# A mixture-of-experts loop on one core: the loads of the counts ahead of the down products, and eight gather products inside the first turn

## The chip, the cores and the metric

The kernel runs on one core of a Trainium2 chip. The time is that of one execution on the device, in microseconds; the median of the runs is compared. Beside the timed runs there is one execution under the hardware profiler, and all rows below are of it.

## What is computed

One inference step of a one-layer decoder with a prompt of 256 tokens and 64 sample tokens (8 sequences of 8), 320 tokens in all, all in float32, D = 1024. First a mixer (retention and mLSTM heads), then a mixture of experts, which is what the change touches:

```
logits = x @ w_router + b_router
top_vals, top_idx = top_k(logits, 4);  gates = softmax(top_vals)
for each expert e of 32, over the tokens xe that chose it:
    hu   = xe @ w_up[e] + b_up[e]                 # 1024 -> 2048
    gate = min(hu[:, :1024], 7);  lin = clip(hu[:, 1024:], -7, 7)
    y    = ((lin + 1) * gate * sigmoid(1.702 * gate)) @ w_down[e] + b_down[e]
    out[token] += weight * y
```

The weights of the experts are 8 MB (up) and 4 MB (down) each, 32 times, and every byte of them is read once.

## The kernel before, in words

Each engine runs a program of its own, and semaphores order them. Behind the mixer the normalised rows of the tokens are split into three bfloat16 parts (`h2p`, parts 0 to 2, in three tiles of 128, 128 and 64 tokens), so that a product with a 0/1 matrix `P` gathers an expert's tokens exactly. `part0`, `part1` and `part2` are the semaphores that count finished tiles of each part. ScalarE makes parts 0 and 1, VectorE makes part 2 (L2107). The last tile of part 2 is the last piece of `h2p` that is made.

`gather_first` (L986 to L1000) runs ahead of the loop: for each part and tile it waits for that piece and adds eight products into two PSUM banks; behind the last it counts up `gathered`, and ScalarE and VectorE copy the banks to `xg`, the up products' stationary operand. Then TensorE waits for `counts_ready` (the numbers of tokens of the experts, which VectorE writes as integers, L2278) and enters the loop over the experts, `pe.Fori(0, NE)` (L1212), which calls `expert(e)`:

- down products of expert `e - 2`, if `e >= 2` (`BEHIND`), in the version for its size (`by_size`: 32, 64, 96 or 128 rows; two compares and branches, L303, L304, L310). The size comes from `count_two_back` (L1206), a load of one number from SBUF into a register of TensorE's sequencer. The first products are the bias (L1077), the others are L1095.
- two more such loads, `count_at(e + 1)` and `count_at(e + 2)` (L1210): the size of this expert and of the next.
- up products of expert `e` (L1049, bias L1053), in four pieces of two chunks of 128 rows; each piece of `w_up` is waited for (`piece_in`) and given back (`piece_done`).
- the gather of the next expert (L1009), the scatter of an earlier expert's result in three tiles (L1105), turning the activations (L1059) and the gate weights (L1113). In turns 0 and 1, which have nothing to scatter, some filling products stand there (L518).

The compares, branches, register operations and loads are instructions of TensorE's sequencer; the views list them as PEldq. The sequencer goes through its program in order and hands the products to the array, which may be behind it.

SyncE brings the weights: four pieces of `w_up` of 2 MB (L435) and four of `w_down` of 1 MB (L440) for each turn, each into the place of the same piece of an earlier expert as soon as `piece_done` says that it is free. There is room for the up weights of one expert and the down weights of one, and the issue order is fixed: four up pieces of `e`, then four down pieces of `e - 1`.

In this input the experts' sizes differ: turn 0's up products are the 96 version, turns 1 and 2 the 32 version, turn 3 the 96 version, and so on; turn 17 has the only 128.

Of the kernel before, what the change touches and what calls it, by code (L numbers as in the profile page):

```python
# [14 lines left out]
KD = D // 128  # L15
SEQ, NSEQ, TS = 256, 8, 8
NTOK = SEQ + NSEQ * TS
NT = 3
# [67 lines left out]
def build(nc, a):  # L86
# [6 lines left out]
    with ctx:  # L93
# [3 lines left out]
        psum = ctx.enter_context(nc.psum_tensor("psum", [128, 8, 512], F32))  # L97
# [12 lines left out]
        def at_bf(off, *shape):  # L110

            n = int(np.prod(shape))
            v = mem[:, off:off + n // 2].bitcast(BF)
            if len(shape) == 1:
                return v
            names = "abcd"[:len(shape)]
            return v.rearrange(f"p ({' '.join(names)}) -> p {' '.join(names)}",
                               **{k: s for k, s in zip(names, shape)})
# [22 lines left out]
        def K(name, *shape):  # L141
            v = tabs[name]
            return at(const_off[name], *(shape or (v.shape[1],)))
# [5 lines left out]
        P = at_bf(cT_off, NT, 128); bsel = at_bf(cT_off + 192, 128)  # L149
# [55 lines left out]
        h2p = at_bf(o, 3, NT, D); o += 3072  # L205
# [62 lines left out]
        def S(name):  # L268

            if name not in sems:  # L270
                sems[name] = ctx.enter_context(nc.semaphore(name))
            return sems[name]
# [21 lines left out]
        def dealt(k):  # L294

            return slice(256 * (k // 2) + k % 2, 256 * (k // 2) + 256, 2)
# [78 lines left out]
        def tok(t):  # L375
            return slice(128 * t, 128 * t + ROWS[t])
# [132 lines left out]
        def _(pe):  # L509
# [17 lines left out]
            for k in range(KD):  # L527
                last = pe.transpose(psum[:, 0, 32 * k:32 * k + 9], crow[0:9, 128 * k:128 * k + 128], ident[0:9, 0:9])
# [103 lines left out]
            for k in range(KD):  # L632
                last = pe.transpose(psum[:, q % BANKS, 32 * k:32 * k + 32], prow[0:32, 128 * k:128 * k + 128],
                                    ident[0:32, 0:32])
# [11 lines left out]
            for n in range(4, 16):  # L646
# [7 lines left out]
                if name.startswith("mqk"):  # L654

                    for m in range(4):
                        q = Q[f"{name}_{m}"]
                        bank_free(q)
                        for k in range(KD):
                            if n == 4 and m == 0:  # L660
                                pe.wait_ge(S("h_ready"), k + 1)
                            last = pe.matmul(psum[:, q % BANKS, 0:NTOK], w[:, k, 128 * m:128 * m + 128], hT[:, k, :],  # L662
                                             start=(k == 0), stop=(k == KD - 1))
# [6 lines left out]
                else:  # L670

                    for t in range(NT):
# [6 lines left out]
                        for k in range(KD):  # L679
                            if t < 2:  # L680
                                last = pe.matmul(psum[:, q % BANKS, :], hT[:, k, tok(t)], w[:, k, :],  # L681
                                                 start=(k == 0), stop=(k == KD - 1))
                            else:
                                for u in range(2):
                                    last = pe.matmul(psum[64 * u:64 * u + 64, q % BANKS, 0:256], hT[:, k, tok(t)],  # L685
                                                     w[:, k, 256 * u:256 * u + 256], start=(k == 0),
                                                     stop=(k == KD - 1))
# [8 lines left out]
                if name == "mqk1":  # L696
# [5 lines left out]
                    for k in range(KD):  # L702
                        g = k % 4
                        last = pe.matmul(psum[32 * g:32 * g + 32, q % BANKS, 0:NTOK], wg[:, k, :], hT[:, k, :],
                                         start=(k < 4), stop=(k >= 4))
# [4 lines left out]
                    for t in range(NT):  # L710
                        last = pe.matmul(psum[0:ROWS[t], q % BANKS, 8 * t:8 * t + 8], lgTm[:, tok(t)],
                                         K("fold")[:, 0:8], start=True, stop=True)
                    last.then_inc(S("projected"), 1)
                if name == "mv":

                    pe.wait_ge(S("qk_ready"), 1)
                    for t in range(NT):
                        q = Q[f"km{t}"]
                        bank_free(q)
                        for h in range(H):  # L720
                            last = pe.transpose(psum[0:ROWS[t], q % BANKS, 128 * h:128 * h + 128],
                                                qkT[:, H + h, tok(t)], ident)
                        last.then_inc(S("projected"), 1)
                    pe.wait_ge(S("cbuf_ready"), 1)
                    for u in range(2):
                        q = Q[f"conv{u}"]
                        bank_free(q)
                        for k in range(4):
                            last = pe.transpose(psum[0:27, q % BANKS, 128 * k:128 * k + 128], cbuf[:, 4 * u + k, :], ident)
# [3 lines left out]
                if name == "rv":  # L733

                    for h in range(2 * H):
# [4 lines left out]
                        for t in range(NT):  # L740
                            last = pe.transpose(psum[:, q % BANKS, tok(t)],
                                                src[0:ROWS[t], t, 128 * (h % H):128 * (h % H) + 128],
                                                ident[0:ROWS[t], 0:ROWS[t]])
# [208 lines left out]
            for j in range(4):  # L952
                last = pe.transpose(psum[:, 3, 128 * j:128 * j + 128], modr_late[:, j, :], ident)
# [32 lines left out]
            def gather_first():  # L986

                pe.wait_ge(S("h2p_zero"), 1)
                pe.wait_ge(S("P_ready"), 1)
                for b in range(2):  # L990
                    pe.matmul(psum[:, 4 + b, :], h2p[64:128, 0, 2, 0:128], h2p[64:128, 0, 2, 0:512],
                              start=True, stop=False)
                for part in range(3):
                    for t in range(NT):
                        pe.wait_ge(S(f"part{part}"), t + 1)
                        for k in range(KD):
                            last = pe.matmul(psum[:, 4 + k // 4, 128 * (k % 4):128 * (k % 4) + 128],
                                             h2p[:, part, t, dealt(k)], P[:, t, :],
                                             start=False, stop=(part == 2 and t == NT - 1 and k % 4 == 3))
                last.then_inc(S("gathered"), 1)  # L1000

            def gather(i, count, turned, e=None):

# [111 lines left out]

            def expert(e):

                with pe.If(e >= BEHIND):
                    by_size(pe, count_two_back(e), lambda slots: down(e - 2, slots))
                with pe.Else():  # L1120
                    pe.nop()
                count, count_next = count_at(e + 1), count_at(e + 2)
                by_size(pe, count, lambda slots: up(e, e, slots))
                gather(e + 1, count_next, e + 1, e)

                pe.wait_ge(S("gate_ready"), e + 1)
                pe.wait_ge(S("lin_clipped"), e + 1)
                with pe.If(e >= BEHIND):
                    pe.wait_ge(S("y_copied"), e + 1)
                    scatter(e, 0)  # L1130
                    scatter(e, 1)
                with pe.Else():
                    pe.nop().then_inc(S("scattered"), 1)
                    pe.nop().then_inc(S("scattered"), 1)
                    with pe.If(e < 1):
                        fill(14, 6)
                    with pe.Else():
                        fill(3, 6)
                pe.wait_ge(S("xg_ready"), e + 3)
                by_size(pe, count, lambda slots: turn_activations(e, slots))  # L1140
                pe.wait_ge(S("added"), 3 * e + 1 + CLEARED)
                turn_weights(e, 2)
                with pe.If(e >= BEHIND):
                    scatter(e, 2)
                with pe.Else():
                    pe.nop().then_inc(S("scattered"), 1)
# [61 lines left out]
            def count_at(i):  # L1208
                where = slice(i, i + 1) if isinstance(i, int) else bass.ds(i, 1)
                return pe.value_load(counts_i[0:1, where], min_val=0, max_val=NTOK)  # L1210

            with pe.Fori(0, NE) as e:  # L1212
                expert(e)
# [1149 lines left out]
```

## Time and profile before

| | |
|---|---|
| median of 3 runs | 1293.07 us (1290.18 to 1297.4) |
| the profiled execution | 1288.86 us |
| its span, first to last instruction | 1287.1 us |
| mean granted clock of TensorE | 0.976 |
| TensorE busy | 1158.1 us, 90% of the span |
| VectorE, ScalarE, GpSimd busy | 29%, 14%, 6% |
| moved by DMA | 467.36 MB, mean 363 GB/s |
| the loop's first up product, its last | 320.8 us, about 1247 us |

The busy share of TensorE counts pipelined products whose ends are modelled, so it says little on what could be saved. More is read from the chain of work that ended last (which engine each stretch of the span hung on), from the DMA view of a stretch, and, for the sequencer's instructions, from the view of one source line. A line of that view has the engine, the operation, the count, then the shortest, middle and longest duration in ns, and the first and the last start in us.

### The profile page before, as it was taken

How to read it: one execution, taken by the hardware profiler on the slowest of the kernel's cores; microseconds unless marked ns; L12 is line 12 of the kernel's file. 1: busy time of each engine (PE TensorE's matmuls, PEld its weight loads, DVE VectorE, ACT ScalarE, POOL GpSimd, SP SyncE). 2: the span in 40 equal slices, each digit the busy share in tenths (PEclk: the TensorE clock that was granted, in tenths of full speed). 3: DMA queues.
4: the chain of work that ended last, by engine and by line, in shares of the span. 5: the costliest groups of instructions: out<-in, count | busy, mean ns of one | idle time of the engine just before them, and what ended most of it. 6: DMA issues, size and time to landing. Idle time of an engine off the chain costs nothing.

```text
span 1287.1 us, 23335 instructions
## 1 busy us (share of the span) xinstructions
PE 1158.1 (90%) x8688; PEld 567.6 (44%) x8691; DVE 376.0 (29%) x819; ACT 182.4 (14%) x357; POOL 71.1 (6%) x178
## 2 busy tenths in 40 slices
PE   5999999997889999998999998999777988888887
PEld 4655447544334445443455444444322334343332
DVE  0164214847211221331222122132211221221226
ACT  3112232213001100111101100010100000011001
POOL 1010000531000000000000000000000000000001
PEclk9999999998989999999999999999988999998999
DMA  9944635883689999999999999999999999999993
GB/s 367 362 157 170 243 132 197 254 319 139 257 339 407 397 427 424 428 425 427 427 425 427 424 425 426 425 410 427 426 427 427 426 426 427 424 425 426 427 425 150
DMA packets 62481, 467.36 MB, mean 363 GB/s; under 512 B 6538, under 2 KB 24910, under 8 KB 26730
## 3 DMA queue, kind: packets, MB, share of 16 engines
q1 hardware_dynamic: 59770, 461.86, 87.3%
q10 hardware_dynamic: 2288, 4.37, 1.1%
q0 software_dynamic: 384, 0.59, 0.2%
q8 instruction: 28, 0.46, 0.1%
q14 instruction: 11, 0.09, 0.0%
HBM read 459.78 MB, written 6.42 MB: 362 GB/s over the span
## 4 chain that ended last, share of the span: by engine, by line
PE 57%; DMA 36%; DVE 3%; issue 2%; ACT 1%; POOL 0%; SPq 0%; ACTq 0%; POOLq 0%; DVEq 0%
DMA mem<-in_w_up 34%; PE psum L1049 20%; PE psum L1095 9%; PE psum L681 6%; PE psum L1105 5%; PE psum L662 3%; PE psum L1009 3%; PE psum L868 2%; DMA mem<-in_mod_chunks 2%; PE psum L685 2%; PE psum L537 1%; PE psum L872 1%; PE psum L1113 1%; PE psum L1059 1%; PE psum L1053 1%
## 5 line engine op out<-in xcount | busy, mean ns | idle before, releaser
L1049 PE MATMUL psum<-mem 128*32 128x512 f32 (+2 forms) x2432 | 397.0, 622 | 77.7 <-DMA mem<-in_w_up 69.4
L1049 PEld LDWEIGHTS psum<-mem 128*32 128x32 f32 (+2 forms) x2432 | 136.0, 123 | 331.0 <-issue 192.9
L1095 PE MATMUL psum<-mem 128*32 128x512 f32 (+3 forms) x1024 | 208.6, 595 | 0.0
L2190 DVE TENSOR_SCALAR mem<-psum 128x256 f32<-128x256 f32 (+3 forms) x32 | 19.2, 602 | 545.0 <-PE psum L1053 545.0
L1105 PE MATMUL psum<-mem 128*128 128x512 f32 x360 | 143.1, 608 | 3.3 <-DVE mem L2191 2.2
L1095 PEld LDWEIGHTS psum<-mem 128*32 128x32 f32 (+3 forms) x1024 | 94.2, 128 | 87.8 <-issue 59.9
L2223 DVE TENSOR_TENSOR mem<-mem,psum 128x1024 f32<-128x1024 f32 (+1 forms) x90 | 94.1, 1045 | 94.4 <-PE psum L1105 94.4
L681 PE MATMUL psum<-mem 128*128 128x512 f32 x192 | 84.2, 595 | 0.0
L1498 ACT ACTIVATE mem<-mem 128x256 f32<-128x256 f32 (+3 forms) x32 | 17.9, 561 | 451.5 <-DVE mem L2190 451.5
L1009 PEld LDWEIGHTS psum<-mem 128*128 128x128 bf16 x2232 | 73.3, 98 | 18.1 <-issue 17.9
L1009 PE MATMUL psum<-mem 128*128 128x64 bf16 (+1 forms) x2232 | 77.0, 195 | 0.0
L1105 PEld LDWEIGHTS psum<-mem 128*128 128x128 f32 x360 | 49.0, 171 | 52.0 <-issue 47.5
L1718 POOL CAST mem<-mem 128x128 bf16 (+1 forms) x33 | 10.9, 330 | 937.7 <-PE psum L1095 894.1
L681 PEld LDWEIGHTS psum<-mem 128*128 128x128 f32 x192 | 36.0, 190 | 43.7 <-issue 43.6
L2161 DVE TENSOR_SCALAR mem<-mem 128x128 bf16<-128x128 f32 (+1 forms) x99 | 22.2, 281 | 69.3 <-issue 69.2
L1514 ACT COPY mem<-psum 128x256 f32<-128x256 f32 (+2 forms) x29 | 14.1, 485 | 183.9 <-PE psum L1095 183.9
L662 PE MATMUL psum<-mem 128*128 128x320 f32 x128 | 36.7, 448 | 2.0 <-DVE mem L1778 2.0
L1248 ACT COPY mem<-psum 128x320 f32<-128x320 f32 (+9 forms) x65 | 25.0, 395 | 95.1 <-PE psum L681 68.1
L1520 ACT COPY mem<-psum 128x320 f32<-128x320 f32 x32 | 13.7, 428 | 155.0 <-PE psum L1105 148.2
L537 PE MATMUL psum<-mem 128*32 128x128 f32 x768 | 25.1, 286 | 7.4 <-DMA mem<-in_mod_chunks 6.5
L662 PEld LDWEIGHTS psum<-mem 128*128 128x128 f32 x128 | 25.0, 196 | 13.1 <-DMA mem<-in_in_chunks 2.1
L1531 ACT COPY mem<-psum 128x1024 f32<-128x1024 f32 x30 | 30.5, 1018 | 0.0
(276 smaller groups left out, 799.6 us busy)
## 6 DMA issues: line engine op xcount, KB each, us to landing
mem<-in_w_up SPq DMA_DIRECT2D x128, 2048.0 KB, 22.0
mem<-in_w_down SPq DMA_DIRECT2D x128, 1024.0 KB, 16.0
mem<-in_mod_chunks SPq DMA_DIRECT2D x12, 2048.0 KB, 12.5
mem<-in_in_chunks SPq DMA_DIRECT2D x8, 2048.0 KB, 10.1
mem<-in_out_chunks SPq DMA_DIRECT2D x2, 2048.0 KB, 9.9
mem<-in_x_prompt ACTq DMA_DIRECT2D x2, 1024.0 KB, 7.1
mem<-in_state_ret SPq DMA_DIRECT2D x4, 512.0 KB, 8.7
mem<-in_state_mlstm_c SPq DMA_DIRECT2D x4, 512.0 KB, 7.8
```

The lines of the kernel that those rows point to most:

```text
L537: last = pe.matmul(psum[32 * t:32 * t + 32, bank, 0:128], cT[:, k, :], w[:, k, 128 * t:128 * t + 128], start=(k == 0), stop=False)
L662: last = pe.matmul(psum[:, q % BANKS, 0:NTOK], w[:, k, 128 * m:128 * m + 128], hT[:, k, :], start=(k == 0), stop=(k == KD - 1))
L681: last = pe.matmul(psum[:, q % BANKS, :], hT[:, k, tok(t)], w[:, k, :], start=(k == 0), stop=(k == KD - 1))
L685: last = pe.matmul(psum[64 * u:64 * u + 64, q % BANKS, 0:256], hT[:, k, tok(t)], w[:, k, 256 * u:256 * u + 256], start=(k == 0), stop=(k = ...
L868: last = pe.matmul(psum[:, 6 + u, :], hT[:, k, tok(t)], w[:, k, :], start=(k == 0), stop=(k == KD - 1))
L1009: last = pe.matmul(psum[:, 4 + k // 4, 128 * (k % 4):128 * (k % 4) + slots], h2p[:, part, t, dealt(k)], P[:, t, 0:slots], start=(part == 0 ...
L1049: last = pe.matmul(out, xg[:, 2 * c + h, cols], moving, start=(c + h == 0), stop=False)
L1095: last[c] = pe.matmul(psum[slots * q:slots * q + slots, first + u, :], turned, place(c, 2, D)[:, piece % 2, 512 * u:512 * u + 512], start= ...
L1105: last = pe.matmul(out, G[:, tok(t)], yd[:, u, :], start=True, stop=True)
L1248: act.copy(*pairs[-1]).then_inc(S("evacuated"), 1)
L1531: act.copy(yd.rearrange("p u n -> p (u n)"), flat(6, D)).then_inc(S("y_copied"), 1)
L2223: TT(v, v, src, ALU.add).then_inc(S("added"), 1)
```

## The change

In `expert(e)` the two loads of L1210 move from behind the down products to the start of the turn. `gather_first` leaves out its last eight products, those of part 2 and tile 2, and the signal behind them. They are issued inside the loop, in the branch that a turn without down products takes, and there only where `e < 1`; they wait for `part2` as before and count up `gathered`. So TensorE waits for `counts_ready`, enters the loop, loads both counts and compares twice ahead of these eight products. The numbers of products, loads and transfers stay as they are.

```diff
                 for part in range(3):
                     for t in range(NT):
-                        pe.wait_ge(S(f"part{part}"), t + 1)
-                        for k in range(KD):
-                            last = pe.matmul(psum[:, 4 + k // 4, 128 * (k % 4):128 * (k % 4) + 128],
-                                             h2p[:, part, t, dealt(k)], P[:, t, :],
-                                             start=False, stop=(part == 2 and t == NT - 1 and k % 4 == 3))
-                last.then_inc(S("gathered"), 1)
+                        if part < 2 or t < NT - 1:
+                            gather_part(part, t)
+
+            def gather_part(part, t):
+
+                pe.wait_ge(S(f"part{part}"), t + 1)
+                for k in range(KD):
+                    last = pe.matmul(psum[:, 4 + k // 4, 128 * (k % 4):128 * (k % 4) + 128],
+                                     h2p[:, part, t, dealt(k)], P[:, t, :],
+                                     start=False, stop=(part == 2 and t == NT - 1 and k % 4 == 3))
+                return last
...
             def expert(e):
 
+                count, count_next = count_at(e + 1), count_at(e + 2)
                 with pe.If(e >= BEHIND):
                     by_size(pe, count_two_back(e), lambda slots: down(e - 2, slots))
                 with pe.Else():
-                    pe.nop()
-                count, count_next = count_at(e + 1), count_at(e + 2)
+                    with pe.If(e < 1):
+                        gather_part(2, NT - 1).then_inc(S("gathered"), 1)
+                    with pe.Else():
+                        pe.nop()
                 by_size(pe, count, lambda slots: up(e, e, slots))
                 gather(e + 1, count_next, e + 1, e)
```

## Rows read from the trace of the kernel before

**Rows 1.** The page: the chain that ended last, by engine.
```profile
PE 57%; DMA 36%; DVE 3%; issue 2%; ACT 1%; POOL 0%; SPq 0%; ACTq 0%; POOLq 0%; DVEq 0%
```

**Rows 2.** The DMA view of 360 to 1240 us: packets, then queues.
```profile
DMA packets 33915, 372.42 MB, mean 423 GB/s; under 512 B 3760, under 2 KB 3760, under 8 KB 3760
...
q1 hardware_dynamic: 33913, 372.41, 100.4%
q14 instruction: 2, 0.02, 0.0%
```

**Rows 3.** The chain in order of time, turn 3: start us, us, what.
```profile
403.86 0.07 issue
403.93 0.38 PE psum L1077
...
407.96 0.03 issue
```

**Rows 4.** The same chain: pieces of it that are transfers.
```profile
541.15 21.85 DMA mem<-in_w_up
...
596.21 25.83 DMA mem<-in_w_up
...
773.08 26.12 DMA mem<-in_w_up
...
893.16 24.86 DMA mem<-in_w_up
```

**Rows 5.** Source lines L1210 and L303 in turn 3 (404 to 409 us).
```profile
L1210 PEldq FUSED_REGOPS  x4: 46/101/151, 405.7 to 406.9; - x4
L1210 PEldq TENSOR_LOAD <-mem x2: 299/301/303, 405.8 to 406.6; - x2
...
L303 PEldq COMPARE_BRANCH  x1: 215/215/215, 407.2 to 407.2; - x1
```

**Rows 6.** Source lines L1075 (turns 3 and 4) and L1077 (turn 4).
```profile
L1075 PEldq EVENT_SEMAPHORE  x1: 51/51/51, 403.8 to 403.8; - x1
...
L1075 PEldq EVENT_SEMAPHORE  x1: 51/51/51, 437.0 to 437.0; - x1
...
L1077 PE MATMUL psum<-mem x2: 382/386/390, 437.5 to 437.7; 128*32 128x512 bf16 x2
```

**Rows 7.** Turn 0, 315 to 324 us: timeline rows, and sequencer lines L1212, L1210, L303.
```profile
315.31 1.21 DVE L2107 TENSOR_TENSOR mem<-mem 64x1024 bf16<-64x1024 f32 x1
...
316.57 0.62 PE L997 MATMUL psum<-mem 128*128 128x128 bf16 x8 [0.21 <-DVE mem L2107]
...
L1212 PEldq MOVE  x2: 38/38/39, 316.6 to 316.7; - x2
...
L1210 PEldq FUSED_REGOPS  x4: 51/103/160, 317.2 to 318.7; - x4
...
L303 PEldq COMPARE_BRANCH  x1: 1142/1142/1142, 319.0 to 319.0; - x1
...
320.77 1.06 PE L1049 MATMUL psum<-mem 128*32 128x512 f32 x1 [3.57 <-issue]
...
323.50 21.88 PE L1049 MATMUL psum<-mem 128*32 128x512 f32 x188 [1.68 <-issue]
```

**Rows 8.** Single issues at 441.7, 478.3, 713.3, 856.6: KB, us from issue to landing.
```profile
mem<-in_w_down SPq DMA_DIRECT2D x1, 1024.0 KB, 4.8
...
mem<-in_w_down SPq DMA_DIRECT2D x1, 1024.0 KB, 5.2
...
mem<-in_w_down SPq DMA_DIRECT2D x1, 1024.0 KB, 7.3
...
mem<-in_w_down SPq DMA_DIRECT2D x1, 1024.0 KB, 4.9
```

**Rows 9.** Turn 2: timeline row, then busy time, clock (last but two), DMA, GB/s.
```profile
371.43 1.06 PE L1077 MATMUL psum<-mem 128*96 128x512 bf16 x2 [1.72 <-issue]
...
371.00:374.30 3.30, 2.87 (x5) 1.35 (x6) 0.32 (x2) 0.00 (x0) 0.00 (x0) 0.50 1.07 454
```

## The prediction

> **What bounds the kernel now.** I read the chain that ended last first, by engine [rows 1]. It is 57% TensorE and 36% DMA, so neither bounds all of the span, and a cost in TensorE's loop has to be asked for turn by turn. The DMA view from 360 to 1240 us [rows 2] shows what the whole loop hangs on: 372 MB of weights at a mean of 423 GB/s, the engines full. It stands empty only where it waits for a slot that TensorE frees late. So the end of the kernel moves by exactly as much as the stream of weights stands empty longer, and TensorE's own delay counts only there.
>
> The chain in order of time says who leads. Up to 541 us it runs through TensorE alone, one turn like the next: tile 2's scatter (L1105), the first down product (L1077), down products (L1095), up products (L1049); rows 3 cut two joints out of one of them [rows 3]. At 541.15 it passes for the first time to the transfer of `w_up`, again at 596.21 and 773.08, and from 893.16 on it stays there to the last turn [rows 4]. In such turns TensorE waits for pieces of `w_up`, and any lag that it carries is gone. I count turns by `e`: turns 0 to 7 are led by TensorE, then turns 11 to 14 (after 630 us, large experts), then 17 and 18 (up to 870 us). In the other turns the stream leads.
>
> **The moved loads, turns 2 and later.** Nothing is added or taken from the loads: they stood between down and up, they now stand ahead of `count_two_back`. Their price as the sequencer's records have it: the two loads of L1210 begin at 405.7, the branch behind them at 407.2 [rows 5], so 1.5 us for both; the load itself is 0.30 us of each, register operations and the assertion are the rest. Where they stand now they cost nearly nothing: the down products were issued ahead, and up follows down by 0.03 us in the chain [rows 3]. I give the move at most 0.1 us back there.
>
> At the head of a turn there is nothing to hide them. In turn 3 the sequencer comes to the last wait ahead of down (L1075) at 403.8, and the first down product starts at 403.93, with the scatter done at 403.86 [rows 3, 6]: the sequencer is as late as the array. Another 1.5 us there is 1.5 us of empty array. In turn 4 the wait is passed at 437.0 and L1077 starts at 437.5 [rows 6]: the scatter covers 0.4 us, and 1.1 us is left. So 1.1 to 1.5 us for each turn; I take 1.5 and 1.1 in the turns that I read and 1.3 elsewhere. Queued behind the loads are down, up, the next gather and all that follow on TensorE; the transfers wait for `piece_done` of down and up, SyncE passes them in order.
>
> The Trainium skill ("TensorE: Matmul & The Clock Gate", § Architectural detail) says that TensorE's queue takes 64 entries. By that rule two loads would be hidden wherever products are queued, and the sum would be some 1 us; at the head of a turn the queue holds four scatter products, and the rows above show that their cover is used up. That rule is the rival "hidden" below.
>
> **The eight products of the first gather, turn 0.** They keep their number and their half microsecond. VectorE hands over the second of the three pieces of `part2` at 315.3, where its last operation begins, and the third at 316.5, where that ends; the sequencer gets past the gather to L1212 at 316.6 [rows 7]. Without the last eight it can get there at about 315.4, so 1.2 us earlier, and read the counts (written ahead of both by L2278) while `part2` is still made. That is the gain. Against it: it reads both counts (1.8 us here, 317.2 to 319.0) and compares twice before the eight products, so they start at about 318.0 and not at 316.57 and end at 318.6. Now 3.6 us lie between their end and the first up product at 320.77, so the copy to `xg` between them doesn't set its time. What sets it is odd: the branch of L303 takes 1142 ns there, against 215 in turn 3, and behind one single up product TensorE sits idle 1.68 us until 323.50 [rows 5, 7]. I read that as code that isn't there yet when the sequencer jumps; it came 3.0 us after the jump over the down products (317.2 to 320.2). With the loads ahead of that jump it is made at 315.4 + 0.2 + 1.8 + 0.4 = 317.8 or so, 0.7 us later than now, and both stalls follow. If it doesn't hang on the jump, turn 0 gains up to 1.2 us; if the sequencer leaves the gather no earlier, it loses 1.5. I take +0.7. Turn 1 does the same work in another order and one compare more: +0.2, between 0 and 0.3.
>
> The Trainium skill ("Runtime: NRT & Kernel Launch", § Instruction fetch mechanics) says that a taken branch to code outside the buffer waits for a DMA, and that TensorE's buffer is 128 KiB, 2048 instructions. The first agrees with the long branch of L303; the second makes a rival, below.
>
> **The sum.** The view of the transfers' landings says where the stream was empty: a piece of `w_down` lands 4.8 us after its issue where nothing is ahead of it, and later by what is (for the issues at 441.7, 478.3, 713.3 and 856.6 us) [rows 8].
> - Turns 0 to 4: 0.7 + 0.2 + 1.5 + 1.4 + 1.1 = 4.9 us. The issues at 441.7 land in 4.8: the stream was empty, all of it counts.
> - Turn 5: 1.3 more; landing 5.2, so 0.4 of cover: +0.9. Turns 6 to 10: behind it the queue is longer than the lag, and the stream takes over at 541: nothing.
> - Turns 11 to 13: 3 x 1.3 = 3.9; the last piece at 713.3 lands in 7.3, cover 2.5: +1.4.
> - Turns 17 and 18: 2 x 1.3 - 0.1 = 2.5; at 856.6 landing 4.9, cover 0.1: +2.4.
> - From 893 us on the stream leads in every turn: nothing.
>
> Together +9.6 us. The profiled execution took 1288.86 us (span 1287.1), so 1298.5 for such a one; the median of the runs shown is 4.2 us higher, and on it 1302.7, say 1302.5. In slower executions the stream is slower and covers more, so the sum is rather an upper middle: 1 us less per stretch gives 7, full price with the worst turn 0 gives 12.
>
> **The rivals.** *Hidden* (0.17): the sequencer runs ahead at the head of the turn more than I think, or the stream covers it. Only turns 0 and 1 are left, +0.9, 1294; half hidden 1297. For it: in the array's rows down and up lie without a gap. Against: the 0.1 us between L1075 and L1077. *Not slower* (0.05): the loads run while `part2` is awaited and turn 0 gains the full 1.2 us, the head of a turn costs nothing, 0.1 us comes back behind down: 1291.8. It decides if L1077 of turns 2 to 4 doesn't move against the scatter ahead of it. *Clock* (0.08): the gap at a turn's head grows from 0.1 to 1.6 us. Such a gap (1.72 us ahead of 371.4) stood before a stretch at a granted clock of 0.50, the 1.2 GHz level [rows 9]. If it falls for 3.3 us in the turns that TensorE leads, each loses up to 1.7 us more: with half of some nine such turns falling, 7 us, 1309. *Code refetched* (0.04): the loop grows by some 20 instructions. Now no code is fetched for TensorE between 360 and 1240 us: only the weights' queue and two small packets of another [rows 2]. If it no longer fits, a stall of 3.0 us as in turn 0 comes in every turn, and in the 12 turns led by TensorE it is 36 us on top: 1339. By the skill's 2048 instructions that is where it would tip; no row shows the loop's size. What is left (0.66) is the forecast, 1299 to 1306.
>
> **The numbers.** Below 0.5%, 6.5 us, a change of this kernel can hardly be told from none. Slower by more: the forecast but for its lowest part (0.61), clock and refetch: 0.73. Within: 0.25. Faster by more: 0.02, for what I don't see. The range 1295 to 1310 takes in the forecast, the clock's case and half of *hidden*; it leaves out *not slower*, the refetch and the rest of *hidden*.
>
> **What would show it.** In the profile after: two loads of L1210's kind ahead of that of L1206 in each turn, and 1.1 to 1.5 us of idle TensorE ahead of L1077 ("issue") in turns 2 and later; the first up product of turn 0 at 321.5, and the run of up products from 324.2; the four issues of `w_down` now at 441.7 at about 446.6; new slices under 420 GB/s near 480 and 715 us; the chain's share of "issue" up from 2% to about 3%. The forecast is wrong if the gap ahead of L1077 stays at 0.1, if it appears but the stream's gaps don't grow, or if TensorE's clock or its code rows show turns that are longer by more than 1.5 us.

## The result and the profile after

| | before | after |
|---|---|---|
| median | 1290.18 us (1289.13 to 1297.4, 5 runs) | 1301.86 us (1299.84 to 1305.44, 5 runs) |
| ratio, 95% interval | | 1.0086 [1.0066, 1.0107] |
| profiled execution | 1288.86 us | 1301.33 us |
| its span, mean granted clock | 1287.1 us, 0.976 | 1299.5 us, 0.978 |
| chain: PE, DMA, issue | 57%, 36%, 2% | 62%, 30%, 4% |

The change costs some 11 us, 0.86% (11.7 us between the two medians). Forecast were 9.6 us and with them 1302.5: the sign and the range held, and the mechanism is the one forecast, with several of its sizes off. That the time itself is met within 0.7 us is luck: the forecast started from a median of 1293.07 us, and over all five runs it is 1290.18, while the forecast cost is 1.5 to 2 us too small.

In the kernel after, TensorE's lines stand 5 lower (L1077 is L1082, L1095 is L1100, L1105 is L1110, L1049 is L1054, L997 is L1002), the loads of L1210 are L1218, that of L1206 is L1214, and the loop's start is L1220. L303 keeps its number.

The page of the kernel after: the chain by engine, and the group of the first down products.

```profile
PE 62%; DMA 30%; issue 4%; DVE 2%; ACT 1%; POOL 0%; SPq 0%; POOLq 0%; ACTq 0%; DVEq 0%
...
L1082 PE MATMUL psum<-mem 128*32 128x512 bf16 (+3 forms) x63 | 19.3, 387 | 45.0 <-issue 45.0
```

The idle time ahead of the first down products is 45.0 us over 30 turns, 1.5 each, and nothing that the profile shows ended it ("issue"): the sequencer was late. The next two views, of turn 3, tell why: first the source line of the moved loads (403 to 406 us), then that of `count_two_back`.

```profile
L1218 PEldq TENSOR_LOAD <-mem x2: 299/306/312, 403.7 to 404.5; - x2
...
L1214 PEldq TENSOR_LOAD <-mem x1: 308/308/308, 405.3 to 405.3; - x1
```

Two loads with their register operations fill the time from 403.7 to 405, and only then comes the third, which alone stood there before. The chain in order of time of the kernel after, turns 3 and 4:

```profile
403.82 1.01 PE psum L1110 x4
404.83 1.56 issue
406.39 0.38 PE psum L1082
406.77 3.65 PE psum L1100 x30
...
439.74 1.03 issue
440.77 0.38 PE psum L1082
```

Against [rows 3] the 0.07 us between scatter and down has become 1.56; in turn 4, where the scatter covers part of the loads, it is 1.03. These are the 1.5 and 1.1 of the forecast.

Where 45 us of idle array become 11 us of kernel is seen in the grouped lines of two stretches of the kernel after: first 380 to 900 us, then 870 to 1262.

```profile
L1082 PE MATMUL psum<-mem 128*32 128x512 bf16 (+3 forms) x33 | 9.9, 379 | 24.3 <-issue 24.3
...
L1082 PE MATMUL psum<-mem 128*32 128x512 bf16 (+2 forms) x25 | 7.5, 378 | 19.5 <-issue 19.5
```

(The two stretches share 30 us and with them one gap of 2 us.) The late stretch has 19.5 us of them, and they cost next to nothing: the stream of weights leads there. Its lag shows in the chain's transfers of `w_up`; kernel after:

```profile
600.92 25.74 DMA mem<-in_w_up
...
779.69 26.70 DMA mem<-in_w_up
...
906.60 23.50 DMA mem<-in_w_up
```

Their ends, 626.7, 806.4 and 930.1, answer to 622.0, 799.2 and 918.0 before [rows 4]: the stream is 4.6, 7.2 and 12.1 us late. From there to the end of the span (12.4 us longer) next to nothing is added. The pieces of `w_down` of [rows 8] are issued at 445.0, 482.9, 721.6 and 868.8 us in the kernel after. The landings of the second and the third (the first and the last are 4.8 too):

```profile
mem<-in_w_down SPq DMA_DIRECT2D x1, 1024.0 KB, 5.6
...
mem<-in_w_down SPq DMA_DIRECT2D x1, 1024.0 KB, 4.8
```

At 721.6 the 2.5 us of queue that stood ahead of that piece before (7.3 - 4.8) are spent: the stream has run dry. Turn 0 in the timeline of the kernel after, and its branch in the source line of L303:

```profile
317.71 0.62 PE L1002 MATMUL psum<-mem 128*128 128x128 bf16 x8 [1.51 <-issue]
324.35 3.98 PE L1054 MATMUL psum<-mem 128*32 128x512 f32 x20 [6.02 <-issue]
```

```profile
L303 PEldq COMPARE_BRANCH  x1: 2977/2977/2977, 318.0 to 318.0; - x1
```

The eight products start at 317.71, where the forecast had 318.0. The branch takes 2.98 us instead of 1.14, and the run of up products starts at 324.35 instead of 323.50 [rows 7]. The DMA view has packets of the instruction queue q8, 16 KB each, at 317.8, 320.9 and 324.6 us before and at 318.2, 321.8 and 325.5 after. The second one ends at 322.25 and 323.02, and the run of up products starts 1.25 and 1.33 us behind that end. That fits the forecast's reading, that turn 0 waits for code.

### The profile page after: what moved, and what is told of

Read it like the earlier page. It is cut to its first block, busy times and chain, and to the rows that moved or that the text cites. A ratio compares the mean times of both kernels' runs of the same rounds, so it can differ in the third digit from the quotient of the medians.

```text
span 1299.5 us, 23306 instructions
## 1 busy us (share of the span) xinstructions
PE 1150.4 (89%) x8688; PEld 572.2 (44%) x8691; DVE 375.9 (29%) x819; ACT 182.5 (14%) x357; POOL 70.1 (5%) x178
## 4 chain that ended last, share of the span: by engine, by line
PE 62%; DMA 30%; issue 4%; DVE 2%; ACT 1%; POOL 0%; SPq 0%; POOLq 0%; ACTq 0%; DVEq 0%
DMA mem<-in_w_up 28%; PE psum L1054 21%; PE psum L1100 10%; PE psum L681 6%; PE psum L1110 6%; PE psum L1014 3%; PE psum L662 3%; PE psum L868 2%; PE psum L685 2%; DMA mem<-in_in_chunks 1%; PE psum L537 1%; DMA mem<-in_mod_chunks 1%; PE psum L1082 1%; PE psum L1118 1%; PE psum L1064 1%
## 5 line engine op out<-in xcount | busy, mean ns | idle before, releaser
L1054 PE MATMUL psum<-mem 128*32 128x512 f32 (+2 forms) x2432 | 388.7, 612 | 56.4 <-DMA mem<-in_w_up 49.5
L1054 PEld LDWEIGHTS psum<-mem 128*32 128x32 f32 (+2 forms) x2432 | 140.8, 122 | 292.7 <-issue 208.4
L1100 PE MATMUL psum<-mem 128*32 128x512 f32 (+3 forms) x1024 | 205.9, 595 | 0.0
L1110 PE MATMUL psum<-mem 128*128 128x512 f32 x360 | 143.1, 608 | 3.0 <-DVE mem L2199 2.2
L1100 PEld LDWEIGHTS psum<-mem 128*32 128x32 f32 (+3 forms) x1024 | 90.5, 128 | 90.7 <-issue 81.4
L1110 PEld LDWEIGHTS psum<-mem 128*128 128x128 f32 x360 | 49.0, 171 | 51.7 <-issue 46.4
L1082 PE MATMUL psum<-mem 128*32 128x512 bf16 (+3 forms) x63 | 19.3, 387 | 45.0 <-issue 45.0
L681 PEld LDWEIGHTS psum<-mem 128*128 128x128 f32 x192 | 36.0, 190 | 43.7 <-issue 43.6
L1082 PEld LDWEIGHTS psum<-mem 128*32 128x32 bf16 (+3 forms) x64 | 4.4, 103 | 70.2 <-issue 70.0
## 6 DMA issues: line engine op xcount, KB each, us to landing
mem<-in_mod_chunks SPq DMA_DIRECT2D x12, 2048.0 KB, 12.5
```

The source lines that it names most:

```text
L1054: last = pe.matmul(out, xg[:, 2 * c + h, cols], moving, start=(c + h == 0), stop=False)
L1082: pe.matmul(psum[0:slots, first + u, :], bsel_down[:, 0:slots], bparts[:, 2 * D + 512 * u:2 * D + 512 * u + 512], start=True, stop=False)
L1100: last[c] = pe.matmul(psum[slots * q:slots * q + slots, first + u, :], turned, place(c, 2, D)[:, piece % 2, 512 * u:512 * u + 512], start= ...
L1110: last = pe.matmul(out, G[:, tok(t)], yd[:, u, :], start=True, stop=True)
```

## Experiments

Ratios are to the kernel before, with their 95% intervals, each kernel beside runs of the one before on the same chip (its medians there 1290.4 to 1291.4 us). "Lag" is how much later than before the last issue of `w_down` in a turn is in the trace.

### The two parts of the change, each alone

The loads alone:

```diff
             def expert(e):
 
+                count, count_next = count_at(e + 1), count_at(e + 2)
                 with pe.If(e >= BEHIND):
...
-                count, count_next = count_at(e + 1), count_at(e + 2)
```

> Only the two loads move ahead of the down products; the first gather stays whole ahead of the loop. Theory (the loads are serial work of the sequencer at the head of a turn, the stream of weights covers them in the turns that it leads): 1.1 to 1.5 us of idle TensorE ahead of the first down product in every turn, and the time goes up by 13 us (11 to 15), about 1 us more than with the whole change, because in turn 0 the jump over the down products, and with it the fetch of the code behind it, now comes 1.8 us later without the head start of 1.2 us. Rival (the cost sits in the moved gather products): less than 3 us. Rival (both parts are independent and the gather costs 0.7 to 1): 11 us.

Measured: 1303.65 us (1300.8 to 1309.78, 6 runs), 1.0092 [1.0059, 1.0124]. In turns 3 and 4 the gap ahead of L1077 is 1.56 and 1.03 us, as in the changed kernel.

The eight products alone: `gather_first` and the branch of `e < 1` as in the diff of the change, the loads stay behind the down products.

> Only the last eight gather products move into the first turn; the loads stay behind the down products. Theory: the sequencer leaves the gather 1.2 us earlier and jumps at once, so the code behind the jump arrives about 1.2 us earlier, the up products of turn 0 run from about 322.3 instead of 323.5, and the kernel gets 1.2 us (0 to 2) faster; no idle time ahead of the first down product. Rival (the gather part costs what turn 0 lost in the whole change): 1 us slower. Rival (turn 0 hangs on the data, not on the code): no change, up products from 323.5.

Measured: 1293.0 us (1289.11 to 1296.5, 12 runs), 1.0010 [0.9991, 1.0029]. In turn 0 the run of up products comes 5.8 us after the end of `part2`, against 7.0 before and 8.0 in the changed kernel; with the loads alone it is 8.7. So that part gains 1.2 us at its place, as argued, and the loads cost 1.7 there; the sum is 0.5, where both together measure 1.0. In both of these kernels, too, the run starts 1.3 us behind the end of the second packet of q8 that follows `part2`. In the time the gain isn't seen: it is smaller than the interval, and the profiled execution has a longer stretch at a granted clock of 0.50 in turn 2 (372.3 to 379 us) than the one before.

What follows: the loads make the whole loss.

### The dose: one load ahead, and four

```diff
             def expert(e):
 
+                count = count_at(e + 1)
                 with pe.If(e >= BEHIND):
...
-                count, count_next = count_at(e + 1), count_at(e + 2)
+                count_next = count_at(e + 2)
```

> Only the load of this turn's count moves ahead of the down products (0.75 us instead of 1.5), the gather stays whole. Theory with cover by the stream: the head of a turn loses 0.35 to 0.75 us, turns 0 to 4 sum up to 2.5 to 3 us, turns 11 to 13 lose less than the 2.5 us that the stream has in reserve there and cost nothing, turns 17 and 18 cost 1: together 4 us (2.5 to 5.5), less than half of the loads alone. Rival (cost in proportion to the loads, no cover): 6.5 us or half of the loads alone.

Measured: 1297.08 us (1293.56 to 1304.51, 12 runs), 1.0042 [1.0023, 1.0061]. The timeline of that kernel, turns 3 and 4:

```profile
407.18 0.38 PE L1077 MATMUL psum<-mem 128*32 128x512 bf16 x1 [0.74 <-issue]
...
440.79 0.38 PE L1077 MATMUL psum<-mem 128*32 128x512 bf16 x1 [0.26 <-issue]
```

One load is 0.8 us of gap less than two (1.56 - 0.74, 1.03 - 0.26). The time, half of the whole loss, doesn't tell apart the two expectations: the interval holds both.

Four, by two unused loads more in the changed kernel:

```diff
             def expert(e):
 
+                count_at(e + 1)
+                count_at(e + 2)
                 count, count_next = count_at(e + 1), count_at(e + 2)
```

> The changed kernel, with two loads of counts more, unused, at the head of every turn: four there in place of two. Theory (the stream's cover at the joints is spent by the first two loads, so the next two count in full in the turns that TensorE leads, some 12 of them at 1.5 us): 12 to 20 us on top of the changed kernel, 1314 to 1322; lag of w_down against the kernel before about 8 to 9 us at turn 4 (3.3 with two loads) and 10 to 12 us after turn 10 (4.6 with two). Rival (the cost of a head gap is mostly its side effect on the clock or the code, which is there once): 3 us or less on top, 1302 to 1305.

Measured: 1337.65 us (1335.17 to 1339.75, 5 runs), 1.0358 [1.0336, 1.0380]. That is 36 us on top of the change, against 12 to 20 expected; the lag is 17.3 us at turn 4 and 31.6 at turn 10, of which 2.5 us stood ahead of the loop already (the end of `part2` in that execution). The theory has only half of it. The chain of that kernel, turns 3 and 4:

```profile
413.10 2.83 issue
415.93 0.58 PE psum L1082
416.51 4.96 PE psum L1100 x30
...
450.80 2.33 issue
453.13 0.59 PE psum L1082
453.72 5.13 PE psum L1100 x30
```

The gap is 1.3 us longer than after the change, as it should be. But the same 30 down products take 4.96 and 5.13 us, against 3.65 in the changed kernel. The windows of the down products tell why: kernel with four loads (415.9 to 419.3 and 453.2 to 456.6), then the changed kernel (406.4 to 409.8); the granted clock is the last but two.

```profile
415.90:419.30 3.40, 3.37 (x21) 1.71 (x25) 1.48 (x6) 0.00 (x0) 0.00 (x0) 0.54 0.97 405
...
453.20:456.60 3.40, 3.40 (x18) 1.60 (x21) 1.52 (x6) 0.00 (x0) 0.00 (x0) 0.51 0.00 0
```

```profile
406.40:409.80 3.40, 3.40 (x33) 1.92 (x37) 1.48 (x6) 0.00 (x0) 0.00 (x0) 1.00 1.02 439
```

Behind the longer gap TensorE gets 1.2 GHz for 3.4 us. Between 400 and 860 us the chain has 13 such heads, and behind 12 of them the granted clock fell; the down products there are 1.3 to 1.7 us longer. So 13 x 1.3 + 12 x 1.6 = 36 us, and 35.8 were measured. That the two meet so closely is in part chance: the sum leaves out some 5 us of turns 1 and 2, where gaps and products are longer as well, and it takes nothing off for the turns in which the stream covers a part. The size of the two terms, about half the loss each, stands. It is the rival *clock* of the prediction, with the mechanism that it named: not in the changed kernel, but one step further on.

Counted over all of turns 3 to 31 and not over the chain alone, the gaps are 2.23 to 3.09 us, and the clock fell behind 23 of 29 of them; behind those of 3.09 and 2.95 us (turns 19 and 16) it didn't.

### The place: two unused loads more, late or early

The kernel before, with two loads more at the head of the turn, once in turns 19 to 31, where the stream leads, and once in turns 0 to 18:

```diff
             def expert(e):
 
+                with pe.If(e >= 19):
+                    count_at(e + 1)
+                    count_at(e + 2)
+                with pe.Else():
+                    pe.nop()
```

> The kernel before with two more loads at the head of the turn, whose values nobody uses, in turns 19 to 31 alone (the stream of weights leads there); in the other turns one more compare and branch stands at the head. Theory (TensorE's delay counts only where the stream stands empty for it): 13 x 1.5 = 20 us of added sequencer work cost nothing, the compares cost 0.1 to 0.2 us in some twelve turns: 0 to 3 us in all. Rival (every turn pays): 15 to 20 us.

Measured: 1293.21 us (1289.19 to 1298.32, 12 runs), 1.0020 [1.0000, 1.0041]. The grouped lines of that kernel, 870 to 1262 us:

```profile
L1077 PE MATMUL psum<-mem 128*32 128x512 bf16 (+2 forms) x27 | 8.9, 407 | 25.2 <-issue 25.2
```

25.2 us of empty array there (1.8 before) make at most 5 us of time and perhaps none; a price wherever the gap stands is refuted. Behind five of these gaps (1.71 to 2.46 us) the clock fell as well, and the same 5 us hold that too.

With `e < 19` in place of `e >= 19`:

> The kernel before, with two loads of counts more, whose values nobody uses, at the head of turns 0 to 18; the loads of the kernel stay behind the down products. It is the other half of the run with the same two loads in turns 19 to 31, which measured 1.002. Theory (a load at the head of a turn costs its 0.75 us in the turns that TensorE leads, 2 to 8, 11 to 14 and 16 to 18, less the stream's cover at each joint): about what the loads alone, moved, cost, 10 to 14 us, 1301 to 1305, with 1.1 to 1.6 us of idle array ahead of the first down product in turns 2 to 18 and 0.1 in turns 19 and later. Rival (what costs is that the loads are gone from behind the down products, so that up follows down worse, or that the compare of the size comes too soon behind its load): then loads that are merely added cost nothing, 1290 to 1293.

Measured: 1315.26 us (1311.97 to 1320.68, 5 runs), 1.0179 [1.0157, 1.0201]: 23 us (24.9 between the medians). The rival, that added loads cost nothing, falls; the theory's size is half of what came. The chain of that kernel, turns 3 and 4:

```profile
413.84 1.97 issue
415.81 0.56 PE psum L1077
416.37 5.16 PE psum L1095 x30
...
450.84 1.44 issue
452.28 0.38 PE psum L1077
452.66 3.65 PE psum L1095 x30
```

The added compare and branch make each gap 0.4 us longer than in the changed kernel (1.97 and 1.44 against 1.56 and 1.03), and behind four of the 12 heads between 400 and 860 us the clock is low: 12 us as for the loads alone, 12 x 0.4 = 5, 4 x 1.6 = 6, together 23. This is an account and no proof: the profiled execution, from which the four are counted, is the slowest of the five (1320.68 us). The gap's length doesn't decide by itself: behind gaps of 1.83, 1.88, 1.97 and 2.10 us it fell, behind others of 1.86, 2.00 and 2.07 it didn't. In the changed kernel the gaps of turns 3 to 17 are 1.03 to 1.67 us, and it fell behind none. It can, behind such a gap: with the loads alone it did once, in turn 26, behind 1.65 us.

### The rival of the code

Filling products in a branch that is never taken, behind the loads of the kernel before, so that the loop grows and does nothing else:

```diff
                 count, count_next = count_at(e + 1), count_at(e + 2)
+                with pe.If(count >= NTOK):
+                    fill(8, 6)
+                with pe.Else():
+                    pe.nop()
```

> The kernel before with 8 filling products (some 20 instructions) in a branch of the loop behind the two loads that no turn takes: its size grows by as much as in the change. Theory (the change's growth of the loop costs nothing): no code packet between turn 1 and the loop's end, 0 to 1 us slower for one compare and jump. Rival (refetched code): packets of code in every turn and 20 us or more.

Measured: 1292.81 us (1289.92 to 1296.32, 10 runs), 1.0009 [0.9990, 1.0028]. From 360 to 1240 us the DMA view shows the weights' queue and one packet of q14, as after the change (two of q14 before), and none of q8: growth by some 20 instructions costs nothing that the time shows. With `fill(32, 6)` in place of `fill(8, 6)`:

> The same with 32 filling products that no turn runs, some 70 instructions more than the kernel before. Seven packets of 16 KB are fetched from the loop's entry to turn 1 and none then; if the loop nearly fills what TensorE can hold (eight such blocks), 70 more instructions cross into a ninth, and packets come in every turn with stalls of up to 3 us each: 10 to 100 us slower. If there is room left: 0 to 1 us.

Measured: 1808.81 us (1800.95 to 1811.48, 4 runs), 1.3995 [1.3939, 1.4050]. The page of that kernel: the queue of instructions q8 and the chain by engine; below, the branch of L303 in all turns from 403 to 1740 us, and from the waits the largest of the array itself.

```profile
q8 instruction: 307, 5.03, 1.3%
...
PE 70%; issue 26%; DVE 2%; ACT 1%; DMA 1%; POOL 0%; SPq 0%; POOLq 0%; ACTq 0%; DVEq 0%
```

```profile
L303 PEldq COMPARE_BRANCH  x166: 67/176/7845, 403.8 to 1738.1; - x166
```

```profile
PE psum L1077 <- issue: 207.1, 30, 10.9
PE psum L1009 <- issue: 135.0, 30, 6.0
PE psum L1105 <- issue: 71.8, 27, 8.2
```

Before and after the change q8 has 28 packets in the whole execution and none between 360 and 1240 us; here it has 307, of which 169 lie between 360 and 1240, some nine for each turn. So code of the loop is fetched anew in every turn, and the array stands in front of the down products, the gather and the scatter; a branch of L303 takes up to 7.8 us, where before none from 400 us on takes more than 0.22. The price is 16 us a turn (517 / 32). Not all of it is waiting: the mean granted clock is 0.844 instead of 0.976, and TensorE is busy for 1301.0 us instead of 1158.1 with the same products. The rival was real, and the changed kernel stays on the good side of it. Its price was argued far too low: 3.0 us per turn in the twelve that TensorE leads, where it is 16 in all 32, with several packets a turn instead of one and TensorE leading everywhere (DMA has 1% of the chain).

### Another place for the down products

If what costs is a sequencer that has too much to read at the head of a turn, then down should stand behind work that is queued. Down products of `e - 1` at the end of the turn, their count read behind the up products; the call behind the loop for the last but one expert goes:

```diff
-                with pe.If(e >= BEHIND):
-                    by_size(pe, count_two_back(e), lambda slots: down(e - 2, slots))
-                with pe.Else():
-                    pe.nop()
                 count, count_next = count_at(e + 1), count_at(e + 2)
                 by_size(pe, count, lambda slots: up(e, e, slots))
+                count_down = count_at(e)
...
+                with pe.If(e >= BEHIND - 1):
+                    by_size(pe, count_down, lambda slots: down(e - 1, slots))
+                with pe.Else():
+                    pe.nop()
```

> A version meant to beat both: the loop is turned by a quarter, so that down products of expert e - 1 end turn e instead of those of e - 2 beginning it, in the same place of TensorE's order. The loop's first code is then the loads and the up products, and in turn 0 nothing is jumped over. The count for down is loaded behind the up products are issued. Theory (turn 0 hangs on the fetch of the code behind the jump): from the end of part2 to the run of up products 3 to 4.5 us instead of 7.0, with one stall of code left instead of two; the loads behind down stay hidden but for 0.5 us in turns with 32 rows; together 3 us (1 to 5) faster than before, 1288. Rival (the two stalls of turn 0 are not code but the sequencer's own work): 0 to 0.5 us faster, run of up products still 6.5 us or more behind part2.

Measured: 1289.37 us (1285.37 to 1294.37, 12 runs), 0.9978 [0.9955, 1.0000]. Its timeline in turn 0, then its branch there, then its chain in turn 4:

```profile
319.64 6.92 PE L1049 MATMUL psum<-mem 128*32 128x512 f32 x52 [1.65 <-DVE mem L2282]
```

```profile
L303 PEldq COMPARE_BRANCH  x1: 374/374/374, 318.7 to 318.7; - x1
```

```profile
435.62 1.01 PE psum L1105 x4
436.63 0.32 PE psum L1077
436.95 3.65 PE psum L1095 x30
440.60 0.46 issue
441.06 9.22 PE psum L1049 x41
```

No gap is left ahead of L1077; 0.46 us stand between down and up instead. In turn 0 no down code lies between the loads and up: the branch of L303 takes 0.37 us, and the up products come 3.4 us after the end of `part2` instead of 7.0, released by the copy to `xg` (L2282). So both stalls of [rows 7] do hang on the jump over the down products: from 316 to 326 us q8 has two packets here and three in the kernel before. In the time, 2.8 us (0 to 5.8) of the expected 3 are there.

The last version has the eight products too, behind both loads, where `e < 1`; the loads stand ahead of everything in the turn, as in the changed kernel, but down does not follow them:

> The turned loop, and in it the last eight gather products behind the two loads of counts, in the first turn alone, as the change has it. Theory: here both loads are read while the last part2 is awaited, with no jump between, so the run of up products comes some 0.3 to 1.2 us earlier than in the turned loop alone; together 3.5 us (1 to 6) faster than before, and the loads ahead cost nothing as down isn't behind them. Rival (loads ahead of anything cost what they cost in the change): 8 us slower than the turned loop alone.

Measured: 1291.32 us (1288.42 to 1295.31, 12 runs), 1.0003 [0.9985, 1.0021]. The 3.5 us expected are missed, and the rival, 8 us more than the version above, too: it is 3.2 us more, which the intervals hardly tell from none. In both versions down products are queued ahead of the loads at the start of a turn, and the whole version costs nothing that is measured against the kernel before. The first up product comes another 0.9 us earlier than in the version above, and again the time doesn't show it.

## Why the prediction was right, and where it missed

- **What bounds.** Held. The lag counts where the stream is empty: 24.3 us of gaps up to 900 us make nearly the whole 11, 19.5 us behind make next to nothing, and the two runs that add loads late (+2.6 us) and early (+23 us) say the same.
- **The heads of turns 2 and later.** Held: 1.56 and 1.03 us read, 1.5 and 1.1 forecast, 1.5 in the mean of 30 turns.
- **Back at the joint of down and up: at most 0.1 us.** Missed. The two timelines, before and after, turn 3:

```profile
404.37 3.59 PE L1095 MATMUL psum<-mem 128*32 128x512 f32 x29
...
407.99 20.86 PE L1049 MATMUL psum<-mem 128*32 128x512 f32 x192
```

```profile
406.82 3.59 PE L1100 MATMUL psum<-mem 128*32 128x512 f32 x29
...
409.97 21.05 PE L1054 MATMUL psum<-mem 128*32 128x512 f32 x192
```

Up starts 3.62 us behind this run of down products before, 3.15 after: 0.5 us came back, and 0.16 in turn 4. The 0.03 us of "issue" in [rows 3] looked like no gap, but an up product that is ready starts 0.4 us before the modelled end of the run ahead of it.
- **Turn 0: +0.7.** It lost 1.0 by the run of up products. The first up product at 321.5 missed: none ran alone, and the first came with the run at 324.35, since the branch itself took a good part of the wait (2.98 us). That the code behind the jump sets the time is shown by the version without that jump and by the packets of q8.
- **Turns 0 to 4: +4.9, issues at 446.6.** They came at 445.0, +3.3. Of the 1.6 that lack, the clock in turn 1 has all: the profile before shows 1.2 GHz from 357.3 to 360.7 us, over up products; the one after has its low stretch at 351.7 to 355.1, over the filling products, where a wait of the sequencer covers nearly all of it (4.98 us from the first filling product to the first up product, 4.76 before). So TensorE made up 1.6 us of its lag. That this comes with the execution and not with the change is likely, as the padded loop of `fill(8, 6)`, with the loads in their old place, has it over the filling products too (355.6 to 359.0 us), but there is one profile of each kernel, and it isn't shown.

The two profiles have it so: kernel before, then after, 357.3 to 360.7 us and, after, 351.7 to 355.1; and, for a term below, 805.6 to 812.4 us.

```profile
357.30:360.70 3.40, 3.40 (x20) 0.92 (x16) 0.00 (x0) 0.00 (x0) 0.00 (x0) 0.50 0.34 67
...
805.60:812.40 6.80, 6.74 (x35) 3.17 (x38) 3.14 (x3) 1.44 (x2) 0.00 (x0) 1.00 1.03 434
```

```profile
351.70:355.10 3.40, 2.94 (x15) 2.15 (x16) 0.67 (x3) 0.00 (x0) 0.00 (x0) 0.51 0.84 352
...
357.30:360.70 3.40, 3.40 (x36) 1.06 (x32) 0.11 (x1) 0.28 (x1) 0.00 (x0) 1.00 0.21 39
...
805.60:812.40 6.80, 5.97 (x39) 2.75 (x40) 1.61 (x4) 0.42 (x1) 0.00 (x0) 0.50 1.01 423
```

- **Turns 5 to 10: 5.8 in all by then.** 4.6 measured: what turn 1 gave, less than a size off.
- **Turns 11 to 13: +1.4, then nothing up to 16.** Turn 13 gave 1.2: the last pieces land at 726.4 against 720.6, a lag of 5.8 after 4.6. But turns 14 and 15 gave 0.6 and 0.8 more (last landings 750.1 and 756.5, then 779.6 and 786.8). This term was mis-sized: I took these turns for covered by the queue. Their last pieces of `w_down` land 10.0 and 12.5 us after their issue, but the first ones (issued at 742.1 and 772.8 us) in 6.8 and 6.6, against 10.0 and 10.1 before: only some 2 us were queued ahead of them. The stream from 715 to 765 us moved 411 GB/s after against 428 before.
- **Turns 17 and 18: +2.4.** The stream's lag goes from 7.2 to 12.1. Between 806.4, where the transfer ends that leads, and the end of the scatter at 820.8, 2.8 us are lost against before: the low clock of the rows above. The rest is 2.1, close to the forecast. Seven of the other profiles (loads alone, gather alone, one load, late loads, the small padded loop, both versions with down at the end) have such a stretch between 796 and 816 us too, five of them with no loads added or moved at the heads of turns there. So the change isn't needed for it. The profile before has its own at 770.3 to 773.7 us instead, ahead of a transfer that lands 26 us behind its issue, in a full queue, where it costs nothing.

With both clocks taken out the profiles' difference is 12.5 + 1.6 - 2.8 = 11.3 us, about what the runs have (11.1 by the ratio, 11.7 between the medians); of it the forecast's 9.6 lacks the 1.4 of turns 14 and 15. This is an estimate from one profile of each kernel. The forecast's remark that its sum is rather an upper middle, as slower executions cover more, isn't borne out: the loss is above the sum.

- **The rivals.** *Hidden* falls with the gaps and with the dose. *Not slower* falls: the gap ahead of L1082 is 1.56 us and not 0. *Clock* was not seen at any head of turns 3 to 31 of this change and is shown with longer gaps. *Code refetched* was not seen and is shown with a larger loop, at 40%. The loads are hidden behind queued down products in the last two versions and not at a head where four scatter products are queued. The Trainium skill ("TensorE: Matmul & The Clock Gate", § Architectural detail) gives TensorE's queue a depth of 64; both results go with a queue that hides what stands behind many products, and no run here shows the number. In the run with the large loop 307 packets of instructions go with 26% of "issue" in the chain and with branches of up to 7.8 us. The Trainium skill ("Runtime: NRT & Kernel Launch", § Instruction fetch mechanics) says that a taken branch whose target isn't in the "current 2-page window" has to wait until a DMA has fetched it. For the large loop and for turn 0 the traces agree. For the kernels before and after the measurement says otherwise, and it decides: seven packets of 16 KB come from 310 to 354 us, more than two pages, and then the branches of the loop bring none in 880 us.

**Left open.** What makes the clock fall behind one gap of 1.9 or 2.9 us and not behind the next wasn't tried, nor at how many instructions between the two padded kernels the loop stops fitting. Whether the eight products' 1.2 us ever reach the end isn't settled: 1.0010 and 1.0003 hold both answers.

## What to carry to other kernels

A value that a sequencer loads costs its 0.75 us wherever the array has little queued: read it behind a long block of products, one block ahead of its use, and put what must be read at a loop's head behind work that is already issued. Price such a delay only in the turns where the stream of transfers runs empty, and then check two cliffs beside it: the clock behind a longer gap, which doubled the price here, and the size of the loop's code. Before two traces are subtracted, look where each has its low-clock stretches: here they lay in different places and shifted the difference by 1.6 and 2.8 us, as much as the terms in question.

## What the runs showed of the hardware that was not expected

- Some code that never runs (32 filling products with their weight loads) behind a branch in the loop made the kernel 40% slower, 16 us per turn, with some nine packets of code in each; 8 of them cost nothing that was measured (1.0009).
- A gap of 2.2 to 3.1 us ahead of the down products was followed by some 3.4 us at 1.2 GHz in 23 of 29 turns (12 of the 13 that count for the time); behind the gaps of 1.03 to 1.67 us of the changed kernel's turns 3 to 17 it was in none. So the second pair of loads cost three times the first: 36 us against 11.
- A jump over a block of code that hasn't run yet cost turn 0 some 3.6 us (7.0 against 3.4 us from `part2` to the up products). The wait shows in the branch, behind it or behind its first product: 1.14 us and 1.68 us before, 2.98 and 3.3 after, 0.37 in the branch without the jump.
- The run of up products in turn 0 starts 1.2 to 1.3 us behind the end of the second packet of q8 that follows `part2` in five profiles (before, after, loads alone, gather alone, one load), and 1.9 to 2.3 us behind it in the four of the late, early and four loads and of the small padded loop. Such a stall can be read from the times of the packets.
